# Whole fp32 up-projection pairs placed in twos in a fused decoder layer on eight cores

### What does this kernel compute?

```python
h = rms_norm(x, g_mix)
u, vg, q, k, v, ga, gb = in_projection(h, w_in, ln_v_g, ln_v_b)
...                                        # rotary, spatial gate y_a, windowed attention y_b
merged = sigmoid(ga) * (y_a @ w_pa) + sigmoid(gb) * (y_b @ w_pb)
x = x + merged @ w_o
# conv_ffn
z = rms_norm(x, g_ffn) @ w_up              # 1024 -> 2 * 3072
zc = concatenate([prefix, z], axis=1)
c = conv_b
for t in range(3):
    c = c + conv_w[t] * zc[:, t:t + S]
x = x + (gelu(c[..., :3072]) * c[..., 3072:]) @ w_down
y = rms_norm(x, g_final)
```

### What was edited?

The positions of the whole pairs in the up-projection. There are eleven in both lists; 0, 1 and 2 stay. `WHOLE`, `SPLIT` and all that is derived from them (slots, waits, scales, leads) follow from the list. The split pairs are then 3, 4, 7, 8, 9, 12 to 15 and 18 to 21, where they were 3, 4, 6, 7, 9, 11 to 13, 15, 16, 18, 20 and 22.

```diff
-UP_WHOLE = (0, 1, 2, 5, 8, 10, 14, 17, 19, 21, 23)
+UP_WHOLE = (0, 1, 2, 5, 6, 10, 11, 16, 17, 22, 23)
 WHOLE = tuple(range(C_U)) + (C_U + 1, C_GB, C_O) + tuple(C_UP + j for j in UP_WHOLE)
 SPLIT = [c for c in range(CHUNKS) if c not in WHOLE]
```

### Where does the old version spend its time?

One profiled execution on the slowest core, in us unless ns is written; L12 is line 12 of the kernel. 1 busy time (PEld: TensorE's weight loads), 2 busy tenths in 40 slices (PEclk: granted clock), 3 DMA queues, 4 the chain that ended last, 5 costly groups with the idle time before them and its releaser, 6 DMA issues.

```text
span 220.3 us, 6326 instructions; the slowest of 8 cores (217.2 to 220.3 us)
## 1 busy us (share of the span) xinstructions
PE 206.2 (94%) x2688; PEld 200.7 (91%) x2688; DVE 187.2 (85%) x357; ACT 157.1 (71%) x253; POOL 32.2 (15%) x62
## 2 busy tenths in 40 slices
PE   7699899999989899999999999999999999999970
PEld 7599898999789799999999999999999998999960
DVE  2455899989999978986899989999987999899664
ACT  3305596999985577427398899899978996888530
POOL 1050010004000000000022322515443120000000
PEclk9799999999999999999999999999999999999996
DMA  6999999999999999999989999999999999994302
GB/s 103 276 324 300 318 336 324 341 313 337 347 327 332 336 329 344 323 299 312 351 281 320 306 324 335 347 326 336 320 341 332 341 330 335 324 344 164 115 0 97
DMA packets 10927, 65.48 MB, mean 297 GB/s; under 512 B 1366, under 2 KB 2287, under 8 KB 3474
## 3 DMA queue, kind: packets, MB, share of 16 engines
q1 hardware_dynamic: 10750, 65.05, 89.7%
q10 hardware_dynamic: 148, 0.02, 0.1%
HBM read 63.85 MB, written 1.21 MB: 295 GB/s over the span
## 4 chain that ended last, share of the span: by engine, by line
PE 59%; DMA 18%; DVE 16%; issue 2%; ACT 2%; SPq 1%; DVEq 0%; ACTq 0%
PE PS L841 20%; PE PS L846 12%; PE PS L848 12%; PE PS L847 12%; DMA W<-in_every 11%; DMA Xp<-in_every 7%; DVE Wl L542 6%; DVE cc L785 2%; PE PS L910 1%; ACT Wh L322 1%; DVE ssum L597 1%; DVE H L593 1%; DVE bst L671 1%; DVE Gl L796 1%; SPq L261 1%
## 5 line engine op out<-in xcount | busy, mean ns | idle before, releaser
L542 DVE SCALAR_TENSOR_TENSOR Wl<-W,Wh 128x2048 f16<-128x2048 f32 x40 | 91.1, 2284 | 3.5 <-ACT Wh L322 3.4
L322 ACT ACTIVATE Wh<-W 128x2048 f16<-128x2048 f32 x40 | 75.7, 1903 | 10.5 <-DMA W<-in_every 10.5
L841 PE MATMUL PS<-H,W 128*128 128x131 f32 (+1 forms) x608 | 73.5, 280 | 2.4 <-DMA W<-in_every 2.4
L841 PEld LDWEIGHTS PS<-H,W 128*128 128x128 f32 x608 | 71.2, 193 | 3.2 <-DMA W<-in_every 3.0
L846 PE MATMUL PS<-Hh,Wh 128*128 128x131 f16 x336 | 59.9, 223 | 2.0 <-ACT sig L402 1.3
L848 PE MATMUL PS<-Hh,Wl 128*128 128x131 f16 x336 | 59.9, 221 | 0.0
L847 PE MATMUL PS<-Hl,Wh 128*128 128x131 f16 x336 | 59.8, 220 | 0.0
L846 PEld LDWEIGHTS PS<-Hh,Wh 128*128 128x128 f16 x336 | 32.6, 97 | 3.6 <-ACT sig L402 2.5
L846 PE MATMUL PS<-Gh,Wh 128*128 128x131 f16 x192 | 33.9, 223 | 0.5 <-DVE Gl L796 0.5
L848 PE MATMUL PS<-Gh,Wl 128*128 128x131 f16 x192 | 33.9, 221 | 0.0
L847 PE MATMUL PS<-Gl,Wh 128*128 128x131 f16 x192 | 33.9, 220 | 0.0
(11 more groups left out here) (209 smaller groups left out, 281.3 us busy)
## 6 DMA issues: line engine op xcount, KB each, us to landing
W<-in_every SPq DMA_DIRECT2D x58, 1024.0 KB, 13.4
W<-in_every SPq DMA_DIRECT2D x2, 512.0 KB, 7.4
X<-in_every SPq DMA_DIRECT2D x2, 262.0 KB, 5.0
out_y<-X SPq DMA_DIRECT2D x2, 262.0 KB
Xp<-in_every SPq DMA_DIRECT2D x1, 512.0 KB, 15.1
ws<-in_every SPq DMA_DIRECT2D x1, 512.0 KB, 19.0
out_gm_prompt<-vn SPq DMA_DIRECT2D x1, 256.0 KB
convsb<-in_every SPq DMA_DIRECT2D x1, 144.0 KB, 18.2
```

Of the source, the lines that this page charges most:

```text
L322: A(Wh[:, s % NH, :], W[:, c % NW, :], ACT.Copy, scale=W_UP).then_inc(hi_done, 1)
L542: STT(Wl[:, s % NH, :], W[:, SPLIT[s] % NW, :], W_UP, Wh[:, s % NH, :], ALU.mult, ALU.subtract)\
L841: return MM(out, W[:, c % NW, blk(i)], x, start=first, stop=last)
```

### How long did it take before?

| what | before |
|---|---|
| timed runs, us | 220.75, 221.21, 222.01 (median 221.21) |
| profiled execution, span of the slowest core (core 0), us | 220.3 |
| spans of the eight cores, us | 217.2 to 220.3 |
| busy share of the span: PE, DVE, ACT, POOL | 94%, 85%, 71%, 15% |
| chain that ended last: PE, DMA, DVE | 59%, 18%, 16% |
| DMA, whole span | 65.48 MB, mean 297 GB/s |
| mean granted TensorE clock, core 0 | 0.983 |
| PE, DVE, ACT busy in 150 to 160 us, of 10 us | 10.00, 9.95, 9.55 |

### What was predicted before the run?

TensorE was taken as the bound to the end of the down-projection, its work unchanged in sum. 221.2 us plus 0 to 0.4 us gave a forecast of 221.4 us, range 220.2 to 223.0.

### What happened to the run time?

The kernel now needs 2.5% more time.

The change makes the kernel slower: 226.63 us (median of 4 runs) against 220.98 us (4 runs), ratio 1.0249, 95% interval 1.0212 to 1.0286. In the profiled executions the slowest core's span went from 220.3 to 224.9 us. One of the four runs of the kernel after, 251.18 us, fell in a slower state (a granted clock of 0.82 to 0.85 on the cores of one die, 0.98 to 0.99 on the other) and is in the median but not in the ratio.

What follows compares the result with a forecast made beforehand.

Steps and rivals of the forecast that it cites:

- TensorE is the bound to the end of the down-projection: From 104.85 us to the end of the down-projection TensorE sets the pace, waiting once, for 0.5 us, from 100 to 206 us.
- TensorE's work is the same sum in another order: Eleven whole and thirteen split up-projection pairs are kept; nothing is removed from TensorE, and at most a wait is added.
- at most 0.5 us can be won: The most the change can win is TensorE's one wait of 0.5 us between 100 and 206 us.
- The transfers stay ahead and the first down chunk lands no later: First down chunk's load goes out 0.85 us later, but the queue is 2.8 chunks ahead, so its landing is unmoved.
- A step of VectorE with a split is 3.67 us and one without 1.46: In runs 12 to 15 and 18 to 21 VectorE loses 0.85 us per step against TensorE's 2.81; waits within a few tenths.
- Steps 7 to 14 hold one split fewer: VectorE has one split fewer there than before, up to 2.2 us earlier, against pair 18's low part at 154.46 us.
- Two steps without a split before the down-projection: VectorE has two steps without a split before the down-projection and meets the old schedule at pair 20.
- The way to the other side that was named: Slower, chance 0.3: late releases of 16 and 17 delay the first down chunk about 1 us; VectorE's chain gives 223 us.

### Why was the prediction wrong: the helpers were priced singly, and they wait for each other?

The forecast was 221.4 us with a range of 220.2 to 223.0 and 0.3 for slower; the kernel takes 226.63 us, 2.5% more than before. The main cause is this: ScalarE and VectorE go through the up-projection pair by pair in a fixed order of instructions, each waiting for the other's conv work at every pair. Each split of a weight chunk is one copy on ScalarE (the high part, 1.90 us) and one operation on VectorE (the low part, 2.28 us). Whole pairs in twos bunch the splits of the weights into runs of three and four, and the leads (how many pairs ahead each of the two makes its part) put ScalarE's run two steps ahead of VectorE's. So for some steps ScalarE sets the pace and VectorE idles, then the reverse. Their waits for each other between 108 and 188 us grew from 2.6 and 2.9 us to 10.7 and 8.5, the chain that ends last runs through these two alone from 103.5 to 190.7 us, and TensorE, which waited 0.5 us for them, waits 5.5. That it is this and not the twos as such is shown by changing only the leads of the splits: the same list then takes 222.21 us, and the old list with those leads 225.45. That it is not VectorE's work alone is shown by halving ScalarE's copies with VectorE's work untouched, 222.79 us.

Point by point:

- TensorE is the bound to the end of the down-projection: this held before until 158.5 us, and does not hold after, where the chain has no TensorE row from 103.5 to 190.7 us.
- TensorE's work is the same sum in another order, and what is added is a wait: right. That at most 0.5 us can be won was not put to the test, as nothing was won. From pair 0 to the last down eviction TensorE took 111.85 us with 0.5 of waits, now 117.39 with 5.5; 5.0 of the 5.5 us are the waits.
- The transfers stay ahead and the first down chunk lands no later: right. It landed at 167.4 us, before at 167.46, and between 108 and 188 us ScalarE waited for no chunk (2.2 us before). With ScalarE's copies or VectorE's low parts halved, the pairs still in twos, the loss went to 1.9 us or vanished.
- A step of VectorE with a split is 3.67 us and one without 1.46, by which it has no room but keeps up, with no wait of over a few tenths: this is the step that failed. The 3.67 us are right, and they are in the trace after as before (the instruction behind a low part of 2.28 us starts 2.21 us after it, so that 2.28 and 1.46 make 3.67). But the sum counted VectorE's own work and left out what it waits for: ScalarE's step with a split, 3.40 us. A step without a split cost VectorE not 1.46 us but up to 3.4 when ScalarE had its split there (idle 1.96 or 1.97 us at 132.33, 154.99 and 174.81 us). With ScalarE's copies halved and VectorE's work untouched the kernel took 222.79 us, which gives back 3.8 of the 5.65 us.
- Steps 7 to 14 hold one split fewer, so the low part of pair 18 comes up to 2.2 us earlier than 154.46: it came at 156.50, although pair 0 had begun 1.35 us earlier: 3.4 us late on the pairs' own clock, and 3.9 us later than with the shorter leads (152.58, where the low part of 12 stands at the same 133.83). Between the low parts of 12 and 18 VectorE is idle for 1.26 and 1.97 us, against once for 0.63 with the shorter leads. The rest is one more step in between, since the old leads fall by one at pair 10, in the midst of the run.
- Two steps without a split before the down-projection let VectorE meet the old schedule at pair 20: it did not. One of these two steps held 1.97 us of waiting for ScalarE's split of the first down chunk, whose low part began at 176.31 us and not at 172.12. From there on four steps of 3.67 us carry the delay to the last gated result, where TensorE waits 2.3 us. This chain of VectorE's steps was seen rightly; that ScalarE would start it late was not.
- The way to the other side that was named (transfers late, then VectorE's chain) has the right last link and the wrong first one, and gave 223 us, 3.6 us short. The chance of 0.3 for slower thus rested on another mechanism than the one that came.

The Trainium skill, "PSUM — Partial Sum Buffer", section "Engine vs sequencer instructions", says that the queues of ScalarE, VectorE and GpSimd are strict first in, first out. The trace of the kernel after agrees: ScalarE stands idle for 1.96 us ahead of a gelu (147.79 us). The eviction of the next pair, behind it in the queue, follows at 148.21 us, though that pair's matmuls had ended at 144.9 us and its buffer was free at 147.24.

What the shorter leads leave over, 1.3 us above before, is for the most part one wait of 1.3 us for the low part of the fourth down chunk. TensorE's waits are 1.0 us above those of the kernel before (1.5 against 0.5), and the time from pair 0 to the last down eviction is 1.1 us above (112.92 against 111.85).

What stays open is the half microsecond of the kernel after that no wait row names. A looser coupling of the two helpers (the gelu one pair later, with a fourth buffer of z and cc) was not run.

### What carries over to other kernels?

When two engines hand each other something at every step, a step here cost the longer of the two, so work that is put between the steps must be priced as a sum of maxima: write down, step by step, which engine has an extra piece there, for both, before adding up either. Moving work by a step can be worth as much as halving it: here the other leads gave back 4.4 us and ScalarE's halved copies 3.8. A change in the order of stages and the offsets at which later stages' work is prepared belong together: retune one with the other, here by 4.4 us in either direction.

### What did the runs show that was not expected?

The same three constants (the two leads, and the step up to which they are longer by one) gave 222.21 us (instead of 226.63) with twos and 225.45 us (instead of 221.02) with singles. And busy shares pointed the other way: from 100 to 188 us VectorE was busy 82.59 us before and 78.14 after, ScalarE 74.83 and 71.27. Both helpers were less busy in the slower kernel, since the same work is stretched over more time and idle gaps. Windows of the kernel before and of the kernel after (busy us of PE, PEld, DVE, ACT, POOL; clock, DMA share, GB/s):

```profile
100.00:188.00 88.00, 87.47 (x1153) 87.01 (x1151) 82.59 (x177) 74.83 (x142) 24.70 (x48) 1.00 0.99 328
```

```profile
100.00:188.00 88.00, 83.35 (x1085) 82.49 (x1084) 78.14 (x172) 71.27 (x138) 21.75 (x48) 1.00 0.99 320
```
